# Routing and gathering tokens that are only standardised, with the norm's scale and shift applied after the gather

## The diff under test

LN1's scale and shift leave the path between the standardised tokens and the router: the scale is multiplied into the router's weights, the shift times the weights is summed into the router's bias, and the experts' gathered tokens get scale and shift when ScalarE copies them out of PSUM. The folding is done in the first stage: four instructions of VectorE over `norm_p` and `router_w` (the wide ones over 16 x 36 = 576 elements), a small matmul that TensorE runs after the second of the 16 chunks, and an addition. The residual copy (alpha times the normed tokens) is scaled by GpSimd and ScalarE in transposed form and turned back straight into `total`. ScalarE standardises tile 0 and half of tile 1. The router's matmuls run tile by tile, where before the two tiles alternated. Features are numbered so that each quarter holds those of one quarter of the weights' pieces.

```diff
+ACT_BANKS = (1, 3, 6, 7)
+VEC_BANKS = (0, 2, 4, 5)
+BACK = [(q, t) for q in (0, 2, 3, 1) for t in range(2)]
+BACK_BANK = (1, 2, 4, 5, 6, 7, 1, 2)
...
-        tokens = scaling[:, :].rearrange("p (t d) -> p t d", t=TT)
+        tokens = [scaling[:, (TT - 1 - t) * D:(TT - t) * D] for t in range(TT)]
         rows_flat = rows[:, :, :].rearrange("p t d -> p (t d)")
         y_sb = rows_flat[:, 0:2048].rearrange("p (n c) -> p n c", n=4)
         hid_t = rows_flat[:, 2048:2560]
         room = rows_flat[0:1, 2560:4096]
+        square_room = turned[0:1, 3072:3072 + RANKED * RANKED]
+        h2 = rows_flat.rearrange("p (k t) -> p k t", k=KD)
+        gain_w = square_store[:, 0:KD * (GROUPS + EXPERTS)].rearrange("p (k e) -> p k e", k=KD)
+        bias_w = square_store[:, D - GROUPS - EXPERTS:D]
...
+                if i == 1:
+                    for name, cols in (("router_group_w", slice(0, GROUPS)), ("router_expert_w", slice(GROUPS, GROUPS + EXPERTS))):
+                        src = io[name].rearrange("l (q p k) g -> (l p) q k g", p=P, k=KP)
+                        for q in range(QUARTERS):
+                            sp.dma_start(router_w[:, q * KP:(q + 1) * KP, cols], src[:, q]).then_inc(router_here, 16)
...
-            pool.dma_start(router_w[:, :, 0:GROUPS], io["router_group_w"].rearrange("l (k p) g -> (l p) k g", p=P)).then_inc(gates_here, 16)
-            pool.dma_start(router_w[:, :, GROUPS:], io["router_expert_w"].rearrange("l (k p) g -> (l p) k g", p=P)).then_inc(gates_here, 16)
...
-            pool.wait_ge(h2_ready, 4 * TT)
-            pool.wait_ge(pick_w_ready, 1)
-            for t in range(TT):
-                ins = nc.gpsimd.tensor_scalar(out=by_piece_row(total[:, t]), in0=by_piece_step(tokens[:, t]), scalar1=ALPHA, scalar2=0.0,
-                                              op0=ALU.mult, op1=ALU.add)
-            ins.then_inc(total_ready, 1)
+            pool.wait_ge(params_scaled, 1)
+            for q in range(2):
+                for f in (q, QUARTERS + q):
+                    pool.wait_ge(h2t_act if f in ACT_BANKS else h2t_vec, (ACT_BANKS if f in ACT_BANKS else VEC_BANKS).index(f) + 1)
+                for kk in range(q * KP, (q + 1) * KP):
+                    ins = nc.gpsimd.tensor_scalar(out=h2[:, kk, :], in0=h_t[:, kk, :], scalar1=norm_a[:, N_G1 + kk:N_G1 + kk + 1],
+                                                  scalar2=norm_a[:, N_B1 + kk:N_B1 + kk + 1], op0=ALU.mult, op1=ALU.add)
+                ins.then_inc(h2_pool, 1)
...
-            for name, r in (("ln1_g", N_G1), ("ln1_b", N_B1)):
-                load_rows(raw_n, name, r, KD, norm_here)
+            for name, c in (("ln1_g", N_G1), ("ln1_b", N_B1)):
+                act.dma_start(norm_p[:, c:c + KD].rearrange("p (q k) -> p q k", k=KP),
+                              io[name].rearrange("l (q p k) -> (l p) q k", p=P, k=KP)).then_inc(norm_here, 16)
...
-            def even_banks(dst, turned_sem, done, g, b):
-
-                for f in range(0, 4 * TT, 2):
-                    act.wait_ge(turned_sem, f + 1)
-                    for k in range(4):
-                        kk = 4 * (f % 4) + k
-                        ins = nc.scalar.activation(dst[:, kk, (f // 4) * P:(f // 4 + 1) * P], psum[:, 4 + f % 4, k * P:(k + 1) * P],
-                                                   ACT.Identity, bias=norm_p[:, b + kk:b + kk + 1],
-                                                   scale=norm_p[:, g + kk:g + kk + 1])
-                    ins.then_inc(done, 1)
...
+            def token_root(t):
+
                 act.wait_ge(var_ready, TT + t + 1)
                 nc.scalar.activation(rstd[:, t:t + 1], moments[:, t, 1:2], ACT.Sqrt, bias=eps[:, 0:1]).then_inc(root_ready, 1)
-            even_banks(h_t, h2_turned, h2t_act, N_G1, N_B1)
+
+            def standard(t, q):
+
+                cols = slice(q * 512, (q + 1) * 512)
+                act.wait_ge(offset_ready, t + 1)
+                nc.scalar.activation(by_piece_step(tokens[t][:, cols]), by_piece_row(rows[:, t, cols]), ACT.Identity,
+                                     bias=offset[:, t:t + 1], scale=rstd[:, t:t + 1]).then_inc(tokens_act, 1)
+
+            token_root(0)
+            for q in range(QUARTERS):
+                standard(0, q)
+            token_root(1)
+            for q in range(2, QUARTERS):
+                standard(1, q)
+            for f in ACT_BANKS:
+                t, q = f // QUARTERS, f % QUARTERS
+                act.wait_ge(h2_turned, f + 1)
+                nc.scalar.copy(h_t[:, q * KP:(q + 1) * KP, t * P:(t + 1) * P], turn_bank_of(f)).then_inc(h2t_act, 1)
+
+            def scale_quarter(q):
+
+                for f in (q, QUARTERS + q):
+                    if f in VEC_BANKS:
+                        act.wait_ge(h2t_vec, VEC_BANKS.index(f) + 1)
+                    else:
+                        act.wait_ge(h2t_act, ACT_BANKS.index(f) + 1)
+                for kk in range(q * KP, (q + 1) * KP):
+                    ins = nc.scalar.activation(h2[:, kk, :], h_t[:, kk, :], ACT.Identity, bias=norm_a[:, N_B1 + kk:N_B1 + kk + 1],
+                                               scale=norm_a[:, N_G1 + kk:N_G1 + kk + 1])
+                ins.then_inc(h2_act, 1)
+
+            def take_total(i):
+
+                q, t = BACK[i]
+                act.wait_ge(h2_back, i + 1)
+                nc.scalar.copy(by_piece_row(total[:, t, q * 512:(q + 1) * 512]), by_piece_step(psum[:, BACK_BANK[i], :])).then_inc(h2_ready, 1)
+
             act.wait_ge(logits_t, 1)
             for t in range(TT):
                 at = slice(t * SLOTS, t * SLOTS + GROUPS + EXPERTS)
-                ins = nc.scalar.copy(router_t[at, :], psum[at, t, 0:P])
+                ins = nc.scalar.copy(router_t[at, :], psum[at, 4 + t, 0:P])
             ins.then_inc(logits_copied, 1)
-
-            def take_tokens(t):
-
-                for q in range(QUARTERS):
-                    act.wait_ge(h2_back, t * QUARTERS + q + 1)
-                    nc.scalar.copy(tokens[:, t, q * 512:(q + 1) * 512].rearrange("p (k m) -> p k m", k=KP),
-                                   psum[:, 4 + q, :].rearrange("p (m k) -> p k m", k=KP)).then_inc(h2_ready, 1)
-
-            take_tokens(0)
+            act.wait_ge(params_scaled, 1)
+            scale_quarter(2)
+            take_total(0)
+            take_total(1)
+            scale_quarter(3)
+            for i in range(2, len(BACK)):
+                take_total(i)
...
-                nc.scalar.copy(xg[:, q * 4:(q + 1) * 4, :], psum[:, bank, :].rearrange(
-                    "p (k s) -> p k s", k=4)).then_inc(xg_copied, 1)
+                for k in range(KP):
+                    kk = q * KP + k
+                    ins = nc.scalar.activation(xg[:, kk, :], psum[:, bank, k * P:(k + 1) * P], ACT.Identity,
+                                               bias=norm_p[:, N_B1 + kk:N_B1 + kk + 1], scale=norm_p[:, N_G1 + kk:N_G1 + kk + 1])
+                ins.then_inc(xg_copied, 1)
...
+                if x == 0:
+
+                    act.wait_ge(order_ready, 1)
...
+            wide_w = [P, KD, GROUPS + EXPERTS]
+            dve.wait_ge(norm_here, 16 * 2)
+            dve.wait_ge(gates_here, 16 * 6)
+            dve.wait_ge(router_here, 16 * 2 * QUARTERS)
+            V.tensor_scalar(out=norm_a[:, :], in0=norm_p[:, :], scalar1=ALPHA, scalar2=None, op0=ALU.mult).then_inc(params_scaled, 1)
+            link(V.tensor_tensor(gain_w, router_w[:, :, :], norm_p[:, N_B1:N_B1 + KD].unsqueeze(2).to_broadcast(wide_w), ALU.mult))
+            V.tensor_reduce(out=bias_w, in_=gain_w.rearrange("p k e -> p e k"), axis=AX.X, op=ALU.add).then_inc(bias_w_ready, 1)
+            V.tensor_tensor(router_w[:, :, :], router_w[:, :, :], norm_p[:, N_G1:N_G1 + KD].unsqueeze(2).to_broadcast(wide_w),
+                            ALU.mult).then_inc(router_w_ready, 1)
+            dve.wait_ge(bias_spread, 1)
+            link(V.tensor_tensor(router_b[:, :], router_b[:, :], psum[:, 5, 0:GROUPS + EXPERTS], ALU.add))
...
-                standardise(t, TT + t + 1, rows).then_inc(norm_ready, 1)
-            odd_banks(h_t, h2_turned, h2t_vec, N_G1, N_B1)
+                dve.wait_ge(root_ready, TT + t + 1)
+                link(V.reciprocal(rstd[:, t:t + 1], rstd[:, t:t + 1]))
+                V.scalar_tensor_tensor(out=offset[:, t:t + 1], in0=moments[:, t, 0:1], scalar=-1.0, in1=rstd[:, t:t + 1],
+                                       op0=ALU.mult, op1=ALU.mult).then_inc(offset_ready, 1)
+            for q in range(2):
+                cols = slice(q * 512, (q + 1) * 512)
+                V.tensor_scalar(out=by_piece_step(tokens[1][:, cols]), in0=by_piece_row(rows[:, 1, cols]), scalar1=moments[:, 1, 0:1],
+                                scalar2=rstd[:, 1:2], op0=ALU.subtract, op1=ALU.mult).then_inc(tokens_vec, 1)
+            for f in VEC_BANKS:
+                t, q = f // QUARTERS, f % QUARTERS
+                dve.wait_ge(h2_turned, f + 1)
```

(145 more changed lines are left out.)

27 lines of the change are left out of this document (9 added, 18 removed).

## The computation

```python
h = layer_norm(DN_ALPHA * h + mix, ln1_g[l], ln1_b[l])     # LN1: (v - mean) * rstd * g + b
ffn = hier_moe(h, ...)                                     # router, top-1 group of 4, top-2 of 8 experts
h = layer_norm(DN_ALPHA * h + ffn, ln2_g[l], ln2_b[l])

# hier_moe(x):
lg = einsum("btd,dg->btg", x, wg) + bg                     # group logits
le = einsum("btd,de->bte", x, we) + be                     # expert logits, top 2 within the group
h  = silu(einsum("btd,edf->btef", x, w_gate[g])) * einsum("btd,edf->btef", x, w_up[g])
y  = y + einsum("btef,efd->btd", h * w_full[:, :, g, :, None], w_down[g])
```

## Baseline

| | before |
|---|---|
| median of 3 runs | 1286.47 us (1286.47 to 1288.94) |
| the profiled execution | 1288.76 us, span 1286.9 us |
| busy: TensorE, VectorE, ScalarE, GpSimd | 1071.0, 449.7, 252.3, 248.4 us |
| stretch 40 to 180 us (w_in) | TensorE busy 140.0 of 140.0 us, VectorE 126.0, GpSimd 110.6 |
| stretch 313 to 330 us (routing) | TensorE busy 12.8 of 17.0 us, 172 GB/s |
| stretch 330 to 350 us (first gather and expert) | TensorE busy 20.0 of 20.0 us, 183 GB/s |
| stretch 440 to 1240 us (experts) | TensorE busy 628 of 800 us, DMA share 1.01, 420 GB/s |

### Its profile

How to read it: one execution, slowest core, us unless ns; L and a number is a source line. 1 busy time by engine, 2 the same in 40 slices (tenths; PEclk the granted TensorE clock), 3 DMA queues, 4 the chain that set the end, 5 groups by cost and what they waited for, 6 DMA issues and landing times.

```text
span 1286.9 us, 19351 instructions
## 1 busy us (share of the span) xinstructions
PE 1071.0 (83%) x8232; PEld 623.0 (48%) x8232; DVE 449.7 (35%) x936; ACT 252.3 (20%) x370; POOL 248.4 (19%) x82
## 2 busy tenths in 40 slices
PE   8999999998899779996889666766699967897663
PEld 5999999887534334532424222422245324242222
DVE  6698985314521312043332222111220311122225
ACT  3434468534211000100101000100001001010002
POOL 6787877883200000000000000000000000000001
PEclk9999999999899989998999988987899988999778
DMA  7665654787499999999999999999999999999996
GB/s 228 196 174 163 190 162 166 281 319 315 153 414 409 420 421 421 422 420 421 420 422 419 422 420 421 421 420 421 421 420 416 414 421 420 421 420 420 421 418 254
DMA packets 100598, 461.65 MB, mean 359 GB/s; under 512 B 6969, under 2 KB 40153, under 8 KB 51353
## 3 DMA queue, kind: packets, MB, share of 16 engines
q1 hardware_dynamic: 99616, 459.30, 89.3%
q0 software_dynamic: 384, 0.84, 0.5%
q10 hardware_dynamic: 507, 0.21, 0.1%
HBM read 458.22 MB, written 2.10 MB: 358 GB/s over the span
## 4 chain that ended last, share of the span: by engine, by line
PE 43%; SPq 25%; DMA 24%; DVE 4%; issue 2%; ACT 1%; DVEq 0%; ACTq 0%
PE psum L1452 43%; DMA ring<-in_exp_w_down 17%; SPq L476 15%; SPq L481 9%; DMA ring<-in_exp_w_up 6%; DMA rows<-in_x 1%; DVE region L1286 0%; SPq L508 0%; DVE rows L962 0%; DVE square_store L1085 0%; DVE act_lo L967 0%; ACT turned L842 0%; DVE rows L954 0%; PE psum L1641 0%; DVE stats L933 0%
## 5 line engine op out<-in xcount | busy, mean ns | idle before, releaser
L1452 PE MATMUL psum<-ring,turned 128*32 128x256 f32 (+2 forms) x3584 | 367.4, 462 | 104.8 <-DMA ring<-in_exp_w_up 98.5
L1286 DVE TENSOR_TENSOR region<-region,psum 128x512 f32<-128x512 f32 x248 | 154.8, 682 | 528.6 <-PE psum L1452 528.6
L1452 PEld LDWEIGHTS psum<-ring,turned 128*32 128x32 f32 (+2 forms) x3584 | 150.3, 126 | 324.1 <-DMA ring<-in_exp_w_up 155.9
L608 POOL TENSOR_TENSOR w_lo<-w_raw,w_hi 128x2048 fp32r<-128x2048 f32 x48 | 223.1, 4653 | 56.3 <-ACT w_hi L666 56.3
L1452 PE MATMUL psum<-ring,rows 128*32 128x512 f32 (+3 forms) x1120 | 180.0, 623 | 52.3 <-DMA ring<-in_exp_w_down 46.0
L626 POOL TENSOR_TENSOR region<-region,ring 128x512 f32<-128x512 f32 x2 | 2.5, 1272 | 937.7 <-ACT region L909 937.7
L1452 PEld LDWEIGHTS psum<-ring,rows 128*32 128x32 f32 (+2 forms) x1120 | 50.5, 124 | 144.4 <-issue 81.5
L666 ACT CAST w_hi<-w_raw 128x2048 fp32r<-128x2048 f32 x48 | 91.6, 1908 | 123.1 <-PE psum L1452 105.8
L1452 PE MATMUL psum<-rows,turned 32*128 32x512 f32 (+3 forms) x560 | 103.5, 625 | 1.5 <-ACT rows L873 1.5
L1452 PEld LDWEIGHTS psum<-turned,scaling 128*128 128x128 f32 x704 | 86.1, 199 | 31.9 <-issue 23.0
L1452 PE MATMUL psum<-turned,scaling 128*128 128x128 f32 x704 | 93.2, 288 | 6.4 <-ACT turned L842 4.7
(11 more groups left out here) (227 smaller groups left out, 639.9 us busy)
## 6 DMA issues: line engine op xcount, KB each, us to landing
ring<-in_exp_w_gate SPq DMA_DIRECT2D x128, 1024.0 KB, 25.0
ring<-in_exp_w_up SPq DMA_DIRECT2D x128, 1024.0 KB, 26.9
ring<-in_exp_w_down SPq DMA_DIRECT2D x128, 1024.0 KB, 26.1
w_raw<-in_w_in SPq DMA_DIRECT2D x16, 2048.0 KB, 9.4
w_raw<-in_w_out SPq DMA_DIRECT2D x8, 2048.0 KB, 8.1
rows<-in_x SPq DMA_DIRECT2D x2, 1024.0 KB, 6.4
ring<-in_ln_g SPq DMA_DIRECT2D x1, 1024.0 KB, 11.6
ring<-in_ln_b SPq DMA_DIRECT2D x1, 1024.0 KB, 13.8
```

Source lines behind the costliest of these rows:

```text
L608: nc.gpsimd.tensor_tensor(split_part(w_lo, j), raw_part(j), split_part(w_hi, j), ALU.subtract).then_inc(w_lo_ready, 1)
L1286: V.tensor_tensor(dst, dst, psum[:, 4 + i, :], ALU.add).then_inc(added, 1)
L1452: return nc.tensor.matmul(dst, lhs, rhs, start=first, stop=last)
```

## Forecast, written ahead of the run

From 440 us the experts' weights, at 420 GB/s, were taken to bound the kernel, their restart moving with TensorE's earlier delays. 8.4 + 1.0 + 3.2 - 2.8 - 0.8 - 0.3 = 8.7 us slower: 1295.2 us, range 1290 to 1299.5.

## Timing with the edit

The edit cost 1.1% of the run time.

The kernel after took 1301.16 us (median, 1299.97 to 1304.16) against 1286.47 us: ratio 1.0112, 95% interval 1.0099 to 1.0124, so 14.7 us slower. The profiled execution took 1304.16 us, span 1302.3 us.

A forecast was written before the change was run, and what follows sets the result against it.

The forecast's parts named there:

- the gain in front of the router and the gather: Routing stage: transposes and bank copies ending 2.8 us sooner, and ranks ahead of weights bringing the gather 0.8 us forward.
- A wait put where TensorE has no slack is paid in full: First stage: TensorE is busy all the time between 40 and 180 us, so a wait there is paid in full.
- The size of that wait, 8.4 us: After the second chunk, at 49.1 us, TensorE waits for the bias sums and resumes at about 57.5: 8.4 us.
- this case as a rival: First stage: only GpSimd's block fails to appear; stall 3.7 us, time about 1291 us; no separate chance given.
- The mechanism: VectorE's instructions with all operands in SBUF stand still while GpSimd works: 4.35 us under GpSimd's split, 0.16 us after.
- The clock after the pause, 1 us: First stage, after TensorE's stall: its clock may drop after such a pause, 1 us added.
- Transposes and bank copies end 2.8 us sooner: At the router: transposes and bank copies end some 2.8 us sooner.
- Router's matmuls unpaired, 3.2 us more: Router: matmuls no longer alternate between two column groups; 64 at 70 ns become 64 at about 120 ns, 3.2 us more.
- Ranks ahead bring the gather 0.8 us forward: Between router and gather: ranks computed ahead of weights bring the gather 0.8 us forward.
- The gather sheds time by a better clock: Gather, 6.07 us at a granted 0.61: sheds up to 2 us if TensorE's clock stays up; 0.3 us counted.
- The strongest rival named: First stage: sums ready before TensorE asks, no stall; routing and full-speed gather give 3 us: 1283.5 us; faster given 0.07.

## Afterwards

### Why the prediction was right in its direction and wrong in its size

It forecast 1295.2 us, 8.7 us slower, with a range up to 1299.5; the time was 1301.16 us, 14.7 us slower. The main cause of the outcome is in two places, of about equal weight: TensorE was made to wait for VectorE in the middle of its fully busy first stage (6.5 us), and the routing stage became 7.2 us longer because ScalarE reads and writes there with a stride and the router's matmuls lost their overlap. With the bias sum moved one chunk later, the router's matmuls alternating and the features in natural order, the routing stage took 28.48 us against 31.78 us before and 38.94 us after; part of that difference is TensorE's clock.

The two parts of the sum erred in opposite ways. The wait and its clock were forecast at 9.4 us and cost 6.5 us; everything from the router on was forecast at 0.7 us less and cost 7.2 us more, and another 1 us came behind it. The smaller wait hid part of the second error: with a wait of the forecast size the time would have been further off still. So the step that failed is the gain in front of the router and the gather.

**A wait put where TensorE has no slack is paid in full: right.** The first stage ended 6.5 us later, and with the bias matmul one chunk later and nothing else changed but the addition that reads it, it ended as before (307.31 against 307.41 us), the total falling from 14.7 to 5.6 us over the kernel before.

**The size of that wait, 8.4 us: wrong.** The step assumed that VectorE's first product over 576 elements falls behind GpSimd's next instruction. It began 0.19 us ahead of it, took 0.75 us, and TensorE waited 3.88 us. The prediction had named this case as a rival, with a stall of 3.7 us; the stall came so, but not the 1291 us that it gave for the total. The mechanism is real, it hit the product behind: the same shape took 3.90 us while GpSimd ran and ended 0.6 us behind GpSimd's. The Trainium skill, SBUF — State Buffer, section "SBUF: two separate sides", tells it as an exclusive lock that whichever of the two starts first holds for the whole instruction; by that rule, the trace agrees.

**The clock after the pause, 1 us: too small.** It cost about 2.6 us, the stretch from 53.3 to 57 us being at a granted clock of 0.50 (1.2 GHz) and the next 3 us at 0.77; without the pause it was 1.00. With the wait at 3.9 us this makes 6.5 us where 9.4 us were forecast.

**Transposes and bank copies end 2.8 us sooner: wrong, and this was the costliest step.** The router's matmuls started 9.53 us after w_out where before it was 8.09 us: 1.4 us more in place of 2.8 us less. The prediction gave the 2.8 us without a row for the new work, ScalarE's standardising of 512 columns. One took 1.30 us, because the change moved the reordering of the features, a step of four 4-byte values, from a read of PSUM (0.59 us a copy in the kernel before) to a read of SBUF: with the features in natural order, the same instruction took 0.80 us. Tile 1's root waited 2.8 us behind tile 0. The copies to `total`, which write with the same step, took 1.11 us, and 0.60 us in natural order. With the natural order alone the router started 5.69 us after w_out, 2.4 us sooner than before, so the stride is what the step had left out. The kernels in natural order pair features with other rows of the experts' weights, so only their times are used. With that edit alone the routing stage fell from 38.94 to 29.50 us, below the 31.78 us of the kernel before. About 3.6 us of the 9.4 are the stride's own, an estimate from stretches with equal clock; the rest is the clock, which stayed at 1.00 there.

The Trainium skill, SBUF — State Buffer, section "Door 1: The DMA port swizzle", says that SBUF is accessed in lines of 16 bytes and each access that crosses to a new line pays a penalty. The reads here step by 16 bytes, and 1.30 against 0.80 us agrees. The same section counts a stride of 4 fp32 values as free; here a step of exactly four was not, and the measurement decides.

**Router's matmuls unpaired, 3.2 us more: right.** 4.46 became 7.30 us, 2.8 us more. With only the order of the two tiles put back the block took 3.69 us; at the same clock of 1.00 it takes 6.77 us unpaired, so the order is worth 3.1 us.

**Ranks ahead bring the gather 0.8 us forward: wrong.** From the router's end to the gather it took 11.87 us in place of 9.53 us. VectorE's own chain no longer held the exponentials between masks and one-hot matrix, but VectorE stood idle there for 4.68 us, because TensorE ran the rank matmuls behind 16 transposes. These waited for ScalarE's scaling, which stood behind two of its slow copies. Putting the rank matmuls ahead of the transposes gained nothing (1302.82 us, ratio 1.0124): ScalarE, with copies and two table loads left, then held the first expert by 2.14 us, and 16 matmuls behind that wait took 5.35 in place of 3.65 us. The step had followed VectorE's chain and left out that the residual copy was now ScalarE's work on the same path.

**The gather sheds time by a better clock: wrong in this kernel.** It took 6.61 us where 6.07 us were before. The slow stretches moved with every edit: it took 3.84 us with the bias sum later, 5.53 us with the router in pairs. Why a slow stretch falls where it does was not shown. This is also the larger part of why two edits that saved 9.1 and 4.9 us alone left 3.8 us together, and not 0.7 us: with both, the transposes ahead of the router ran at a clock of 0.50 again, and that stretch with the router's block kept 2.9 us of what the two had saved alone.

**What no step priced: the experts' gathered tokens.** Four activations with a scale and a shift take 1.51 us where one copy took 0.59 us, and TensorE waited 29.9 us for them in place of 10.8 us over the stage. Nearly all of it is under the transfers: the distance between the two kernels' refills grows by only 0.9 us, at the one issued at 390 us in the kernel before. That these waits cause it was not tested by a run. The Trainium skill, ScalarE: Activation LUTs, section "What ACT_TABLE_LOAD costs", gives 186 ns plus 0.833 ns an element, and 93 ns more for each per-partition operand: an estimate of 479 ns for 128 elements, where the trace has 457 ns.

The strongest rival named, that the sums are ready in time and nothing stalls, did not come true: TensorE waited.

### What to carry to other kernels

Before work is moved to another engine, price it by a row with the same operands and the same step between elements, and then ask what else that engine has to do before the next thing others wait for: here ScalarE's root, and its copy of the first gathered tokens. A small helper matmul belongs where its input is ready long before; one chunk later cost nothing, and 3.9 us of waiting had cost 6.5 us. When matmuls of narrow outputs alternate between two halves of the array, keep that order: splitting it took the block from 3.69 to 6.77 us at the same clock. And compare stretches at the same granted clock before a saving is put down to an edit: of the 9.4 us that the natural order saved in the routing stage, about 5.8 us went with the clock.

### What the runs showed of the hardware that was not expected

- ScalarE's activation of 128x512 values in SBUF with two per-partition operands took 1302 ns with a step of 16 bytes and 800 ns without; its copy from PSUM with that step in the written SBUF tile took 1112 ns against 596 ns. VectorE's standardising of the same form took 746 ns with the step and 542 ns without.
- A wait of 3.88 us of TensorE was followed by 3.7 us at a granted clock of 0.50 and 3 us at 0.77. In the routing stage the same 32 matmul instructions of the first gather took from 3.84 us (clock 1.00) to 6.61 us (0.56), by edits elsewhere.
- Whether VectorE's product met GpSimd's instruction was decided by 0.19 us: 0.75 us ahead of it, 3.90 us inside it.
